# Weights laid out in pieces as they are used, a buffer for each square of x, and memory's sum in a score bank

### Which function is being tuned?

```python
def rms_norm(x, g):
    x32 = x.astype(F32)
    y = x32 * lax.rsqrt(jnp.mean(x32 * x32, axis=-1, keepdims=True) + EPS)
    return (y * g.astype(F32)).astype(x.dtype)

def hybrid_layer(x, mem, ln_g, mem_ln_g, qk_g, w_in, b_forget, w_mem_kv,
                 w_br_sb, w_br_fox, w_br_dil, w_br_mem, w_out):
    h = rms_norm(x, ln_g)
    u = jnp.einsum('bsd,de->bse', h, w_in)
...
    mkv = jnp.einsum('bmd,de->bme', rms_norm(mem, mem_ln_g), w_mem_kv)
...
    merged = g[:, :, 0] * y_sb + g[:, :, 1] * y_fx + g[:, :, 2] * y_dl + g[:, :, 3] * y_mm
    return x + jnp.einsum('bsd,de->bse', merged, w_out)
```

### Which lines change?

The weights of both layers are copied on the host into one array in the order of the items, so that an item is one contiguous run of 2 KB in each partition (1 KB for the branch projections), where before it was four runs of 512 bytes. In the first layer's start each square of x has a buffer of its own, ScalarE's squares wait for no sum any more, two of the adds go from VectorE to GpSimd, and VectorE's adds come in another order. `x_sum` and the steps for `mem` get other places among the first group's tiles, in both layers. `mem_sum` writes a score bank in place of the bank T.

```diff
--- before.py
+++ after.py
@@ -41,6 +41,7 @@
 P_SLOTS = 3
 ROOM_AT_END = 4
 ROOM = 5
+FIRST_ADDS = (2, 4, 1, 6, 7)
 CONST_LOADS = 4 + 2 * DEPTH
 
 F32 = mybir.dt.float32
@@ -257,7 +258,7 @@
         return [new(kind, MM if kind[0] == "m" else DIL, i) for kind, i in names]
 
     dense(named(("q", 0), ("k", 0), ("q", 2), ("k", 2), ("q", 4), ("k", 4), ("q", 1), ("k", 1)),
-          [room(), [("x_sum",)]] + [room()] * 4 + [[("mem_square",)]] + [room()] * 2 + [[("mem_rest",)]] + [room()] * 2 + [[("mem_sum",)]] + [room()], lag=2)
+          [room()] * 2 + [[("x_sum",)]] + [room()] * 3 + [[("mem_square",)]] + [room()] * 2 + [[("mem_rest",)]] + [room()] * 2 + [[("mem_sum",)]] + [room()] * 4, lag=2)
     dense(named(("v", 0), ("q", 3), ("k", 3), ("v", 2), ("q", 5), ("k", 5), ("v", 4)),
           [room()] * 2 + [unit for c in range(4) for unit in
                           ([("mem_high", c)] + ([("mem_low", c - 1)] if c else []), room())] + [[("mem_low", 3)], room()], lag=2)
@@ -339,7 +340,7 @@
 IDENT, ONES, HEADSUM, LATER, EARLIER, M_CAUSAL, M_STRICT, M_BAND, M_COMB_T, M_COMB = range(10)
 
 
-def build(nc, x_in, mem_in_dram, ln_gain, mem_ln_gain, qk_gain, w_in, b_forget, w_mem_kv, w_br, w_out,
+def build(nc, x_in, mem_in_dram, ln_gain, mem_ln_gain, qk_gain, w_items, b_forget,
           c_square, c_pick, c_rope, out):
     steps, tiles, stream = plan_layer()
     n_items = len(stream)
@@ -424,6 +425,8 @@
         normed_of = [normed[:, :], o_norm[:, :]]
         turned_of = [turned[:, :], inv_den[:, :]]
         acc = [inv_den, o_norm]
+        first_square_place = [turned[:, :], sig[:, 0, :], sig[:, 1, :], normed[:, :], o_norm[:, :], inv_den[:, :],
+                              square[:, 0, :], square[:, 1, :]]
         turned_probs = [inv_den[:, :], v_dil[:, KT * S:(KT + 1) * S]]
         row_den = forget_col
         gated = [probs[:, i, :] for i in range(2)]
@@ -449,6 +452,7 @@
         first_h_hi = sem("first_h_hi")
         first_h_lo = sem("first_h_lo")
         first_summed = sem("first_summed")
+        first_odd_summed = sem("first_odd_summed")
         x_last = sem("x_last")
         out_stored = sem("out_stored")
         mem_in = sem("mem_in")
@@ -620,7 +624,7 @@
                 turn_users.append((("max", DIL, 0), max_kept, DIL))
                 out_users[2].append((("max", DIL, 1), max_ready, DIL))
             elif s[0] == "mem_sum":
-                turn_users.append(("mem_sum", mem_rstd, "ln"))
+                score_users.append((s, mem_rstd, "ln"))
             elif s[0] == "row":
                 (out_users[s[2] % 2] if in_out_bank(s) else score_users).append((s, row_max, s[1:]))
             elif s[0] == "col":
@@ -745,15 +749,8 @@
         def _(sp):
             def load_item(g):
                 layer, n = divmod(g, n_items)
-                name, half, col = stream[n]
-                if name in BRANCHES:
-                    src = w_br[name][layer, :, :, col:col + P]
-                    dst = w_raw[:, g % RAW_SLOTS, 0:2 * P].rearrange("p (k c) -> p k c", k=2)
-                else:
-                    full = {"in": w_in, "kv": w_mem_kv, "out": w_out}[name]
-                    src = full[layer, :, half * HALF:(half + 1) * HALF, col:col + P]
-                    dst = w_raw[:, g % RAW_SLOTS, :].rearrange("p (k c) -> p k c", k=HALF)
-                sp.dma_start(dst, src).then_inc(w_in_sem[g % RAW_SLOTS], 16)
+                c = slice(0, item_width(g))
+                sp.dma_start(w_raw[:, g % RAW_SLOTS, c], w_items[layer, n, :, c]).then_inc(w_in_sem[g % RAW_SLOTS], 16)
 
             load_item(0)
             for kt in range(KT):
@@ -886,13 +883,13 @@
                         if l:
                             pe.wait_ge(*x_summed.of(KT - 1, ago=1))
                         else:
-                            pe.wait_ge(first_summed, KT - 1)
+                            pe.wait_ge(first_summed, len(FIRST_ADDS))
                         mm(T[:, :], ones, turned[:, :], start=True, stop=True).then_inc(x_total.sem, 1)
                     elif kind == "mem_sum":
-                        wait(pe, turn_ring.before("mem_sum"))
+                        wait(pe, score_ring.before(s))
                         pe.wait_ge(*mem_added.of(3))
                         for i in range(2):
-                            last = mm(T[:, 0:MEM], ones, sig[:, 0, i * MEM:(i + 1) * MEM], start=i == 0, stop=i == 1)
+                            last = mm(R[score_ring.slot(s)][:, 0:MEM], ones, sig[:, 0, i * MEM:(i + 1) * MEM], start=i == 0, stop=i == 1)
                         last.then_inc(mem_total.sem, 1)
                     elif kind == "mm":
                         t, half, i = s[1:]
@@ -1160,9 +1157,7 @@
                 act.activation(h_hi[:, kt, :], xT[:, kt, :], ACT.Copy, scale=ln_all[:, kt:kt + 1]).then_inc(first_h_hi, 1)
 
             def first_square(kt):
-                if kt >= 3:
-                    act.wait_ge(first_summed, kt - 2)
-                act.activation(x_square_place(kt), xT[:, kt, :], ACT.Square).then_inc(first_squares, 1)
+                act.activation(first_square_place[kt], xT[:, kt, :], ACT.Square).then_inc(first_squares, 1)
 
             act.preload_act_table_set("natural_log_exp_and_others")
             first_split(0)
@@ -1171,13 +1166,15 @@
             first_high(1)
             first_square(0)
             first_high(2)
+            first_square(1)
             first_split(1)
-            for kt in range(3, KT):
-                first_square(kt - 2)
+            for kt in range(3, KT - 1):
                 first_high(kt)
+                first_square(kt - 1)
+            first_square(KT - 2)
+            first_high(KT - 1)
+            first_square(KT - 1)
             first_split(2)
-            first_square(KT - 2)
-            first_square(KT - 1)
             act.wait_ge(setup, 2)
             for l in range(DEPTH):
                 Signal.now = l
@@ -1218,7 +1215,7 @@
                             act.activation(mem_square_place(c), memT[:, c, :], ACT.Square).then_inc(mem_squared.sem, 1)
                     elif kind == "mem_sum":
                         act.wait_ge(*mem_total.of(0))
-                        act.activation(mem_rstd_row[:, :], T[:, 0:MEM], ACT.Ln, scale=1.0 / D, bias=eps).then_inc(mem_rstd.sem, 1)
+                        act.activation(mem_rstd_row[:, :], R[score_ring.slot(s)][:, 0:MEM], ACT.Ln, scale=1.0 / D, bias=eps).then_inc(mem_rstd.sem, 1)
                         act.wait_ge(*mem_rstd.of("ln"))
                         act.activation(mem_rstd_row[:, :], mem_rstd_row[:, :], ACT.Exp, scale=-0.5).then_inc(mem_rstd.sem, 1)
                     elif kind == "x_sum":
@@ -1372,16 +1369,20 @@
 
             def first_add(kt):
                 dve.wait_ge(first_squares, kt + 1)
-                if kt >= 2:
-                    dve.wait_ge(first_summed, kt - 1)
-                dve.tensor_tensor(turned[:, :], turned[:, :], x_square_place(kt), ALU.add).then_inc(first_summed, 1)
+                n = FIRST_ADDS.index(kt)
+                if n:
+                    dve.wait_ge(first_summed, n)
+                dve.tensor_tensor(turned[:, :], turned[:, :], first_square_place[kt], ALU.add).then_inc(first_summed, 1)
 
             dve.wait_ge(params_in, 16 * DEPTH)
             for kt in range(KT):
+                if kt == KT - 1:
+                    dve.wait_ge(first_odd_summed, 2)
+                    first_add(1)
+                    first_add(KT - 2)
                 first_low(kt)
-                if kt >= 3:
-                    first_add(kt - 2)
-            first_add(KT - 2)
+                if kt in (3, 5):
+                    first_add(kt - 1)
             first_add(KT - 1)
 
             def h_low(kt, layer):
@@ -1731,6 +1732,13 @@
                                    f(w_hi[:, g % SPLIT_SLOTS, c]), ALU.subtract).then_inc(w_lo_ready, 1)
 
             for g in range(EARLY):
+                if g == EARLY - 1:
+                    for n, kt in enumerate((3, 5)):
+                        pool.wait_ge(first_squares, kt + 1)
+                        if n:
+                            pool.wait_ge(first_odd_summed, n)
+                        pool.tensor_tensor(first_square_place[1], first_square_place[1], first_square_place[kt], ALU.add)\
+                            .then_inc(first_odd_summed, 1)
                 low(g)
             for l in range(DEPTH):
                 Signal.now = l
@@ -1814,14 +1822,21 @@
 
         return t.reshape(-1, KT, P).transpose(2, 1, 0)
 
+    weights = {"in": w_in, "kv": w_mem_kv, "out": w_out, DIL: w_br_dil, SB: w_br_sb, MM: w_br_mem, FOX: w_br_fox}
+    stream = plan_layer()[2]
+    items = np.zeros((DEPTH, len(stream), P, HALF, P), np.float32)
+    for n, (name, half, col) in enumerate(stream):
+        tall = 2 if name in BRANCHES else HALF
+        by_feature = np.asarray(weights[name]).reshape(DEPTH, -1, P, weights[name].shape[-1])
```

(18 more changed lines are left out.)

### Where does the old version spend its time?

One profiled execution on the slowest core, in us unless ns is written; L12 is line 12 of the kernel. 1 busy time (PEld: TensorE's weight loads), 2 busy tenths in 40 slices (PEclk: granted clock), 3 DMA queues, 4 the chain that ended last, 5 costly groups with the idle time before them and its releaser, 6 DMA issues.

```text
span 1243.9 us, 18059 instructions
## 1 busy us (share of the span) xinstructions
PE 1215.8 (98%) x6260; PEld 985.1 (79%) x6260; DVE 631.7 (51%) x1115; ACT 674.5 (54%) x1285; POOL 694.0 (56%) x565
## 2 busy tenths in 40 slices
PE   5999999999999999999998999999999999999998
PEld 4778888777888888888887888887778888888887
DVE  5789633777744322223338985348776442222231
ACT  5666444677554544544456654457765555444541
POOL 3767432475443576776457755236734446777662
PEclk8999999999999999999999999999999999999999
DMA  7444331222222344444355444222222224444442
GB/s 216 115 104 126 95 72 48 63 74 68 60 69 68 85 107 118 102 112 114 102 153 144 119 112 110 51 60 57 72 60 69 69 60 106 111 103 114 109 119 102
DMA packets 209458, 118.72 MB, mean 95 GB/s; under 512 B 9688, under 2 KB 200536, under 8 KB 209368
## 3 DMA queue, kind: packets, MB, share of 16 engines
q1 hardware_dynamic: 209368, 117.56, 36.3%
HBM read 107.04 MB, written 4.19 MB: 89 GB/s over the span
## 4 chain that ended last, share of the span: by engine, by line
PE 89%; DVE 5%; ACT 2%; issue 1%; POOL 1%; DMA 0%; SPq 0%; DVEq 0%; ACTq 0%; POOLq 0%
PE dense L833 74%; PE score L833 6%; PE out L833 3%; PE acc L833 3%; PE acc L1086 1%; PE turn L833 1%; DVE o_norm L1515 1%; DVE turned L1532 1%; DVE og_dil_lo L1523 1%; POOL dk_lo L1800 1%; DVE turned L1529 1%; POOL w_lo L1730 0%; PE turn L937 0%; ACT w_hi L1201 0%; ACT dq_hi L1272 0%
## 5 line engine op out<-in xcount | busy, mean ns | idle before, releaser
L1730 POOL TENSOR_TENSOR w_lo<-w_raw,w_hi 128x512 fp32r<-128x512 f32 (+1 forms) x400 | 503.6, 1266 | 512.5 <-ACT w_hi L1201 457.6
L833 PE MATMUL dense<-h_hi,w_hi 128*128 128x512 f32 x1168 | 472.6, 405 | 7.6 <-DVE h_lo L1370 6.7
L833 PE MATMUL dense<-h_lo,w_hi 128*128 128x512 f32 x1168 | 457.7, 392 | 0.0
L833 PE MATMUL dense<-h_hi,w_lo 128*128 128x512 f32 x1152 | 451.0, 392 | 0.0
L833 PEld LDWEIGHTS dense<-h_hi,w_hi 128*128 128x128 f32 x1168 | 221.1, 189 | 64.0 <-issue 9.9
L1201 ACT ACTIVATE w_hi<-w_raw 128x512 fp32r<-128x512 f32 (+1 forms) x401 | 231.7, 585 | 68.8 <-PE dense L833 68.4
L833 PEld LDWEIGHTS dense<-h_hi,w_lo 128*128 128x128 f32 x1152 | 217.5, 189 | 47.0
L833 PEld LDWEIGHTS dense<-h_lo,w_hi 128*128 128x128 f32 x1168 | 221.2, 189 | 41.6 <-issue 0.8
L1457 DVE TENSOR_TENSOR sig<-dense,x_rstd_row 128x512 f32<-128x512 f32 x48 | 33.2, 692 | 212.9 <-issue 126.5
L1246 ACT ACTIVATE sig<-sig 128x512 f32<-128x512 f32 x48 | 30.4, 633 | 126.8 <-DVE sig L1457 126.8
L1459 DVE TENSOR_TENSOR raw<-dense,x_rstd_row 128x512 f32<-128x512 f32 x80 | 54.9, 687 | 38.0 <-PE dense L833 19.5
(11 more groups left out here) (268 smaller groups left out, 2004.6 us busy)
## 6 DMA issues: line engine op xcount, KB each, us to landing
w_raw<-in_w_in SPq DMA_DIRECT2D x292, 256.0 KB, 2.9
w_raw<-in_w_out SPq DMA_DIRECT2D x32, 256.0 KB, 2.8
v_dil<-in_x SPq DMA_DIRECT2D x16, 256.0 KB, 3.3
w_raw<-in_w_mem_kv SPq DMA_DIRECT2D x16, 256.0 KB, 3.0
turned<-normed SPq DMA_DIRECT2D x48, 64.0 KB, 2.4
inv_den<-o_norm SPq DMA_DIRECT2D x48, 64.0 KB, 2.5
silu_z<-in_mem SPq DMA_DIRECT2D x4, 512.0 KB
w_raw<-in_w_br_dil SPq DMA_DIRECT2D x16, 128.0 KB, 2.4
```

The lines of the kernel that those rows point to most:

```text
L833: return nc.tensor.matmul(o, lhsT, rhs, start=start, stop=stop, skip_group_check=True)
L1730: pool.tensor_tensor(w_lo[:, g % SPLIT_SLOTS, c], w_raw[:, g % RAW_SLOTS, c], f(w_hi[:, g % SPLIT_SLOTS, c]), ALU.subtract).then_inc(w_lo_ ...
```

### How long did it take before?

| what | number |
|---|---|
| median of 3 runs (lowest to highest) | 1246.86 us (1245.73 to 1246.88) |
| the profiled execution: time, span | 1245.78 us, 1243.9 us |
| PE busy, share of the span | 1215.8 us, 98% |
| DVE, ACT, POOL busy | 631.7, 674.5, 694.0 us |
| packets of the hardware queue, their share of 16 engines | 209368, 36.3% |
| load of an item of `w_in`, issue to landing, median | 2.9 us |
| PE busy from 0 to 15, 15 to 20, 20 to 25 us | 6.36, 0.52, 5.00 us |
| granted clock in these stretches | 1.00, 0.52, 0.50 |
| PE busy from 50 to 62, 62 to 100 us | 9.74 of 12, 36.48 of 38 us |
| DVE busy in these stretches | 11.86, 32.19 us |

### What was expected?

TensorE, busy 98% of the span, was taken to set the end, so gains come from its idle stretches. 3.5 (start) + 8 (layers) + 0.5 (layout) = 12 us, giving 1234.9 us; predicted 1235 us, range 1230 to 1241.

### Faster or slower?

Change in run time: -0.28%.

The kernel became faster, but by less than a third of what was forecast: 1242.9 us median of 8 runs (1241.78 to 1243.87) against 1246.35 us of 8 runs before (1244.91 to 1247.63). The ratio is 0.9972, with a 95% interval of 0.9964 to 0.9981; that is 3.45 us by the medians.

What follows compares the result with a forecast made beforehand.

Steps and rivals of the forecast that it cites:

- 3.5 us at the start: First layer's start: `x_sum` 1.5 us earlier, plus 2 us for eight places done ahead of it instead of five.
- 4 us in each layer: At `mem_sum`: 3.8 us of wait and about 1.5 us of slow clock go, less new waits on VectorE.
- 0.5 us for the layout: New weight layout: no TensorE wait hangs on a weight load, so at most about half a microsecond at the start.
- the step that failed: First layer's start: a buffer per square ends ScalarE's wait; VectorE's last low part near 17 us, `x_sum` near 18.
- strongest way to be slower: GpSimd's adds too late for `mem_sum` and VectorE's last low part: 5 us waits, near 1250 us; chance of slower 0.04.
- The later place of `x_sum`: First layer's start: eight places done before the sum instead of five, nine matmuls of 0.23 us, 2 us.
- the half clock after the gap: First layer's start, after TensorE's wait for `x_sum`: the lowered clock stays about as it is.
- the 8 that were counted: Gain at `mem_sum` over both layers, 4 us each, kept out of 10.6 us in all.

### Why was the prediction right or wrong?

The forecast was 1235 us, a gain of 12 us (3.5 us at the start, 4 us in each layer and 0.5 us for the layout), in a range of 1230 to 1241; measured were 1242.9 us against 1246.35, a gain of 3.45 us. In the two traces the start lost 0.64 us, and the layers won 1.64 and 1.96 us.

**What made the kernel faster.** The main cause is that TensorE no longer waits 3.8 us in each layer ahead of `mem_sum`, the sum of memory's squares, for the bank T. With the bank alone changed in the kernel before, the time was 1243.31 us, against 1246.43 us of the kernel before in the same set of runs; with only the earlier place kept and the bank T put back in the changed kernel it was 1242.1 us. Either removes the wait. The new layout of the weights alone gave 1245.73 us, a ratio of 0.9994 with an interval that includes 1. All that was changed at the first layer's start together gave nothing: its second tile was emptied at 31.63 us, before at 30.99.

**The start: the step that failed.** The prediction put the last low part of h near 17 us and the sum of x's squares near 18 us, since ScalarE would no longer wait for VectorE, and counted 3.5 us for this and the later place of the sum. ScalarE did run ahead: its last square ended at 15.56 us. But the low part ended at 21.63 us and the sum began at 23.13 us, 3.65 us later than before, and the start lost 0.64 us. What the step left out is that VectorE's instructions with two operands in SBUF get longer when GpSimd works beside them: the same add took 0.68 us alone and 1.77 us beside GpSimd. The change gave GpSimd two adds more, let ScalarE hand it three weight splits at once (4.92 us of GpSimd without a break), and put VectorE's last low part behind two adds in just that stretch. The prediction's strongest way to be slower, that GpSimd's adds come too late for VectorE's last low part, is not what happened: they ended at 15.38 us, and VectorE's first add behind them began at 16.52 us. With the whole start put back as it was, and all else of the change kept, the kernel took 1237.7 us, 5.2 us less. With all adds on VectorE but the separate buffers kept it took 1239.7 us. So most of the loss is GpSimd's adds and the order that came with them, and a part is the buffers, which let ScalarE run ahead to where GpSimd gets in VectorE's way.

The Trainium skill states, in SBUF — State Buffer, Who interferes with whom, that a VectorE instruction with two SBUF inputs contends with a GpSimd instruction that reads SBUF, and that one with at most one, outside the two-port modes, does not. This case's trace agrees: the instruction that empties a dense bank has one operand in PSUM and took 0.66 to 0.69 us in all 80 cases of the changed kernel's trace, 52 of which overlap an instruction of GpSimd.

**The later place of `x_sum`: right in its kind, and worth more than forecast.** Nine matmuls more ahead of the sum were counted as 2 us, and the half clock after the gap was said to stay about as it is. With the start put back, TensorE waited 2.41 us for the sum in place of 6.39, the granted clock stayed at 1.00 in place of 0.50 to 0.52 between 15 and 25 us, and the second tile was emptied 4.96 us earlier than in the kernel before, though the sum began at the same time (19.42 and 19.48 us). In the changed kernel the same eight places were done before the sum, but TensorE stood still for 3.92 us ahead of the last of them and the granted clock was 0.54 from 20 to 25 us, so nothing of this gain was left.

**`mem_sum`: right mechanism, wrong size.** The prediction said that a score bank takes away the 3.8 us and about 1.5 us of slow clock in each layer, that VectorE, nearly full there, would take some back, and kept 4 us a layer. Both parts were seen: the waits went, `mem_sum`'s matmuls took 1.02 us in place of 2.08, and TensorE then waited 2.11 us in the second layer for ScalarE, GpSimd and VectorE (0.35, 0.76 and 1.00 us). What stayed was 1.64 and 1.96 us between the same pieces of work, 3.6 us in place of the 8 that were counted. From 46 to 81 us VectorE was busy 34.39 of 35 us, and from 46.40 us on its instructions run beside GpSimd's without a break. Here is first VectorE, then GpSimd, in the timeline of the changed kernel:

```profile
46.40 1.78 DVE L1524 TENSOR_TENSOR og_dil_lo<-square,og_dil_hi 128x512 fp32r<-128x512 f32 x1
48.11 1.78 DVE L1539 TENSOR_TENSOR dq_lo<-turned,dq_hi 128x512 fp32r<-128x512 f32 x1
49.81 1.78 DVE L1516 SCALAR_TENSOR_TENSOR normed<-raw,small,square 128x512 f32<-128x512 f32 x1
51.62 0.69 DVE L1460 TENSOR_TENSOR raw<-dense,x_rstd_row 128x512 f32<-128x512 f32 x1
```

```profile
45.90 1.74 POOL L1783 TENSOR_TENSOR probs<-o_norm,rope 128x512 f32<-128x512 f32 x1
47.59 1.74 POOL L1731 TENSOR_TENSOR w_lo<-w_raw,w_hi 128x512 fp32r<-128x512 f32 x1
49.30 1.73 POOL L1768 TENSOR_TENSOR sig<-sig 128x512 f32<-128x512 f32 x1
51.00 1.74 POOL L1731 TENSOR_TENSOR w_lo<-w_raw,w_hi 128x512 fp32r<-128x512 f32 x1
```

One instruction of each starts every 1.70 us. Our reading, argued from these rows, is that VectorE caught up while TensorE stood still before, and that with TensorE going on it cannot. With the low parts of the head squares made for a quarter of the columns (and the high part summed twice in their place), VectorE was busy 32.31 us in that stretch, TensorE did not wait in it, the layers were 1.70 and 1.31 us shorter than in the changed kernel, and the kernel took 1238.95 us. Two waits just behind the stretch, 0.47 and 0.96 us, stayed; so this work of VectorE is a part of what was given back, and not all of it.

**The layout: little by itself, as counted.** No weight load was the last thing that TensorE waited for, and the median landing of a 256 KB item went from 2.9 to 2.7 us. The half microsecond that was counted at the start is not shown: the first matmul began at 6.22 us in place of 6.73 in the changed kernel, but at 7.70 us with the layout alone changed, and at 6.42 us with the old layout and only the bank changed.

**What is still open.** How much the place of `mem_sum` adds to the bank is not settled: in single traces the layers won 0.89 and 0.78 us with the bank alone changed in the kernel before, and 1.81 and 2.02 us in the changed kernel with the bank T put back, while the intervals of their times overlap. At the start, GpSimd's two adds and the order of VectorE's work were put back together, so which of them cost more is not separated.

### What carries over to other kernels?

Work that is moved from VectorE to GpSimd, or that lets an engine feed GpSimd earlier, is to be priced at both engines: where the two overlap with operands in SBUF, the trace showed 1.7 to 1.8 us for what costs 0.7 us on VectorE alone. Taking away a wait of the busiest engine gives back only as much as the next engine has room for; its busy share in that very stretch (11.86 of 12 us for VectorE in the kernel before) says so ahead of time. A reduction that many engines feed is cheap to move a few places later in the order, and it can pay more than the places themselves: here the wait fell from 6.39 to 2.41 us, the granted clock was 1.00 after it in place of 0.50, and the second tile came 4.96 us earlier, where nine matmuls of 0.23 us are 2 us.

### What did the runs show of the hardware?

VectorE and GpSimd both slowed down where both had a queue of instructions with two SBUF operands: VectorE's subtract of 128 by 512 went from 0.69 to 1.78 us, GpSimd's from 1.27 to 1.74 us, and each started one every 1.70 us. That is less than the 1.96 us of the two alone, one after the other, so in these records they do not quite shut each other out. The Trainium skill, in SBUF — State Buffer, SBUF: two separate sides, calls the pair of ports that the two share an exclusive lock under which the other one fully blocks; the growth of both agrees with that, while the measured 1.70 us is shorter than a full block would give.

A third of the packets (70616 in place of 209368) at the same 117.56 MB moved the DMA engines' share from 36.3% to 32.7% only.
